# Long and short matmuls in pairs, and u's two halves summed by TensorE

## What was changed

Three things change. In `wide` (but not in the u stages) and in `experts_out` (but not in the last piece of the program) the eight matmuls of a piece come as long, long, short, short, long, long, short, short, where they came as long, short, four times. ScalarE copies the second half of u's bank to `ah` in fp32r, and a TensorE product of an fp32r identity with it, 214 columns, accumulates onto the first half in PSUM; VectorE's addition is gone, and GELU reads the bank. A bank is used again only after its GELU (`s_gelu`), and so the u tiles rotate over more banks. The identity is rounded once by ScalarE, and later transposes use it.

```diff
+    identr = at("identr", 72, [128, 128], F32R)
+    BY_ONE, BY_TWO = "hlhlhlhl", "hhllhhll"
+    def in_order(order):
+        seen = {"h": 0, "l": 0}
+        for a in order:
+            yield a, seen[a]
+            seen[a] += 1
-    def wide(e, g, q, X, dst, nt):
+    def wide(e, g, q, X, dst, nt, order=BY_TWO):
...
-        for j in range(4):
+        first, last = q == 0, q == KC // 4 - 1
+        for n, (a, j) in enumerate(in_order(order)):
             k = 4 * q + j
-            wh, wl = hi[:, j * 128:(j + 1) * 128], lo[:, j * 128:(j + 1) * 128]
-            e.matmul(both, wh, X.hl[:, :, k, 0:nt], start=(k == 0), stop=False, skip_group_check=True)
-            m = e.matmul(dst[:, 0:nt], wl, X.h[:, k, 0:nt], start=False, stop=(k == KC - 1), skip_group_check=True)
+            if a == "h":
+                m = e.matmul(both, hi[:, j * 128:(j + 1) * 128], X.hl[:, :, k, 0:nt], start=(first and n == 0),
+                             stop=(last and n == 7), skip_group_check=True)
+            else:
+                m = e.matmul(dst[:, 0:nt], lo[:, j * 128:(j + 1) * 128], X.h[:, k, 0:nt], start=False,
+                             stop=(last and n == 7), skip_group_check=True)
...
-    FOUR = 36
     def u_of(r, i):
-        return (0, 1, 6, 7)[i % 4] if r == 0 and i < FOUR else u_bank(r) + i % 2
+        n = RANGES[r][1] - RANGES[r][0]
+        if r == 0:
+            return (0, 1, 6, 7)[(i - n + 2) % 4]
+        if i < 2 or i >= n - 2:
+            return u_bank(r) + (i if i < 2 else i - n + 2)
+        return (4 - u_bank(r)) + (i - 2) % 4
...
-        e.copy(S_[:, i, :], bank[u_of(r, i)][:, TD:2 * TD]).then_inc(S("u_part"), 1)
+        e.copy(ah[:, i, :], bank[u_of(r, i)][:, TD:2 * TD]).then_inc(S("u_part"), 1)
-    def dve_u_sum(e, r, s):
-        i, left = divmod(s - 6, 4)
+    def pe_u_sum(e, r, s):
+        i, left = divmod(s - 5, 4)
...
-        e.tensor_tensor(S_[:, i, :], S_[:, i, :], bank[u_of(r, i)][:, 0:TD], ALU.add).then_inc(S("u_sum"), 1)
+        e.matmul(bank[u_of(r, i)][:, 0:TD], identr[:, :], ah[:, i, :], start=False, stop=True,
+                 skip_group_check=True).then_inc(S("u_sum"), 1)
...
-        e.activation(S_[:, i, :], S_[:, i, :], ACT.Gelu_apprx_tanh).then_inc(S("s_gelu"), 1)
+        e.activation(S_[:, i, :], bank[u_of(r, i)][:, 0:TD], ACT.Gelu_apprx_tanh).then_inc(S("s_gelu"), 1)
...
-        for j in range(4):
-            wh, wl = hi[:, j * 128:(j + 1) * 128], lo[:, j * 128:(j + 1) * 128]
+        for a, j in in_order(BY_TWO if g < NP - 1 else BY_ONE):
             b = bank[v_bank(r, f) + j]
...
-                if r == 0 and 4 <= i < FOUR + 2:
-                    e.wait_ge(S("u_sum"), i - 3)
-                elif i >= 2 and (r or i >= FOUR + 2):
-                    e.wait_ge(S("u_sum"), i0 + i - 1)
+                if r and i == 2:
+                    e.wait_ge(S("v_sum"), 8 * r)
+                if u_before(r, i) is not None:
+                    e.wait_ge(S("s_gelu"), i0 + u_before(r, i) + 1)
                 for q in range(4):
-                    wide(e, P_U[r] + 4 * i + q, q, XA, bank[u_of(r, i)], TD)
+                    wide(e, P_U[r] + 4 * i + q, q, XA, bank[u_of(r, i)], TD, BY_ONE)
                     if r == 0:
                         pe_choice(e, 64 + 4 * i + q)
+                    pe_u_sum(e, r, 4 * i + q)
                     pe_gates(e, r, 4 * i + q)
```

More of the change, by code:

```diff
@@ L134, in build @@
     ident = at("ident", 72, [128, 128])
+    identr = at("identr", 72, [128, 128], F32R)
+    eye = [ident[:, :], ident[:, :], identr[:, :].bitcast(F32), identr[:, :].bitcast(F32)]
     cst = at("cst", 72.5, [128, 8])
@@ L357, in pe_norm_turn @@
                 c = q * 512 + j * 128
-                m = e.transpose(bank[b][:, j * 128:(j + 1) * 128], norm_tmp[i][:, tb, c:c + 128], ident[:, :])
+                m = e.transpose(bank[b][:, j * 128:(j + 1) * 128], norm_tmp[i][:, tb, c:c + 128], eye[i])
             m.then_inc(S("ntr"), 1)
@@ L383, in pe_keep @@
         for _ in range(KEEP[i][n]):
-            a = warm if (i, n) == (0, 0) else ident
-            e.matmul(bank[b][:, 0:128], a[:, :], a[:, :], start=True, stop=True)
+            a = warm[:, :] if (i, n) == (0, 0) else eye[i]
+            e.matmul(bank[b][:, 0:128], a, a, start=True, stop=True)
     def pe_norm_first(e, i, b):
@@ L1117, in pe_choice @@
                 for i, a in enumerate((fl[4], fl[5], fl[7])):
-                    m = e.transpose(bank[4][:, i * 128:(i + 1) * 128], a[:, :], ident[:, :])
+                    m = e.transpose(bank[4][:, i * 128:(i + 1) * 128], a[:, :], eye[3])
                 m.then_inc(S("d_tr"), 1)
@@ L1346, in act_gates, with u_before @@
                   1.0 / 4096).then_inc(S("g_ev"), 1)
-    FOUR = 36
     def u_of(r, i):
-        return (0, 1, 6, 7)[i % 4] if r == 0 and i < FOUR else u_bank(r) + i % 2
+        n = RANGES[r][1] - RANGES[r][0]
[4 more added lines that the diff above has]
+        return (4 - u_bank(r)) + (i - 2) % 4
+    def u_before(r, i):
+        return max((b for b in range(i) if u_of(r, b) == u_of(r, i)), default=None)
     def act_u_part(e, r, s):
@@ L1427, in experts_out @@
         hi, lo = hiR[:, g % NQ, :], loR[:, g % NQ, :]
-        for j in range(4):
-            wh, wl = hi[:, j * 128:(j + 1) * 128], lo[:, j * 128:(j + 1) * 128]
+        for a, j in in_order(BY_TWO if g < NP - 1 else BY_ONE):
             b = bank[v_bank(r, f) + j]
[L1431 to L1435, removed]
+            if a == "h":
+                m = e.matmul(b[:, 0:2 * TD].rearrange("p (a t) -> p a t", a=2), hi[:, j * 128:(j + 1) * 128],
+                             hl[:, :, i, :], start=(i == 0), stop=False, skip_group_check=True)
+            else:
+                m = e.matmul(b[:, 0:TD], lo[:, j * 128:(j + 1) * 128], hl[:, 0, i, :], start=False,
+                             stop=(i == i1 - i0 - 1), skip_group_check=True)
+                if g == NP - 1 and j < 3:
+                    m.then_inc(S("v_end"), 1)
         m.then_inc(S("piece"), 1)
@@ L1545, in pe_end_turn @@
                 m = e.transpose(bank[y_bank(3, tb)][0:n, j * 128:(j + 1) * 128],
-                                yT[1][:, 4 + j, 128 * tb:128 * tb + n], ident[:, :])
+                                yT[1][:, 4 + j, 128 * tb:128 * tb + n], eye[3])
                 if j == 3:
@@ L1564, in pe_y_turn @@
                 m = e.transpose(bank[y_bank(f, tb)][0:n, j * 128:(j + 1) * 128],
-                                yT[f // 2][:, 4 * (f % 2) + j, 128 * tb:128 * tb + n], ident[:, :])
+                                yT[f // 2][:, 4 * (f % 2) + j, 128 * tb:128 * tb + n], eye[3])
             m.then_inc(S("y_tr"), 1)
@@ L1732, in pe_program @@
                     e.wait_ge(S("v_sum"), 8 * r)
+                    e.wait_ge(S("s_gelu"), i1 - 2)
                 elif f == 1:
-                    e.wait_ge(S("u_sum"), i1)
+                    e.wait_ge(S("s_gelu"), i1)
                     e.wait_ge(S("g_ev"), NG * (r + 1))
@@ L1743, in pe_program @@
                     experts_out(e, r, f, i)
+                    if f == 0:
+                        pe_u_sum(e, r, 4 * n + i)
                     for y in range(3):
@@ L1801, in act_program @@
         e.wait_ge(S("start_const"), 48)
+        e.wait_ge(S("ntr"), 16)
+        e.copy(identr[:, :], ident[:, :])
         for s in range(8 * NF):
@@ L1998, in dve_program @@
                     dve_v_sum(e, r - 1, P_U[r] - P_VV[r - 1] + s)
-                dve_u_sum(e, r, s)
                 dve_gates(e, r, s)
@@ L2005, in dve_program @@
                 split_lo(e, P_VV[r] + s + LA)
-                if s < 4:
-                    dve_u_sum(e, r, n + s)
                 dve_gated(e, r, s)
```

## What the kernel has to compute

```python
# first block: attention, then a gated feed-forward (w_up: 2048 x 11008, w_down: 5504 x 2048)
# second block: recurrent and gated mixing, then
def peer(x, w_q, sub_keys, expert_u, expert_v):      # 16384 experts of width 2048
    ...                                              # 8 heads choose 16 experts for every token
    def block(args):
        xt, it, gt = args
        u = jnp.take(expert_u, it, axis=0)
        act = jax.nn.gelu(jnp.einsum('td,tkd->tk', xt, u)) * gt
        v = jnp.take(expert_v, it, axis=0)
        return jnp.einsum('tk,tkd->td', act, v)
```

## Where the time went without the edit

| | |
|---|---|
| median of 3 runs | 2912.43 us (2911.45 to 2915.67) |
| the profiled execution | 2913.45 us, span 2912.0 us |
| TensorE (PE) busy | 2866.7 us, 98% of the span |
| VectorE (DVE) busy | 2069.3 us, 71% |
| ScalarE (ACT) busy | 1563.3 us, 54% |
| mean granted TensorE clock | 0.999 of full speed |
| long matmuls of `wide` (L304) | 3936, of which 2048 in the u stages |
| long matmuls of `experts_out` (L1431) | 2048 |
| DMA engines' busy share, 500 to 900 us | 0.55 |
| the same, 2780 to 2840 us (expert_v) | 0.92 |

### Its profile

The page is one execution under the profiler, slowest core; times in us unless marked ns, Lnnn a source line. Parts: engine busy times, 40 slices in busy tenths (PEclk is TensorE's granted clock), DMA queues, the critical chain, the costliest instruction groups (busy, mean ns, idle before and its releaser), DMA issues.

```text
span 2912.0 us, 45317 instructions
## 1 busy us (share of the span) xinstructions
PE 2866.7 (98%) x18442; PEld 2626.2 (90%) x18442; DVE 2069.3 (71%) x3151; ACT 1563.3 (54%) x2319; POOL 513.2 (18%) x348
## 2 busy tenths in 40 slices
PE   9999999999999999999999999999999999999998
PEld 8888888888888888899898899999999899999897
DVE  5566566666666445666689878988778987778986
ACT  4467755555555444577444556444556444556444
POOL 0011101111111000024110000443111343111631
PEclk9999999999999999999999999999999999999999
DMA  7544455555556554555654656898777898767994
GB/s 263 177 156 145 148 185 188 188 188 186 184 184 217 198 189 172 195 179 176 232 189 160 211 198 208 314 360 332 242 238 243 307 356 320 239 237 256 343 336 152
DMA packets 105658, 654.52 MB, mean 225 GB/s; under 512 B 12526, under 2 KB 13806, under 8 KB 37870
## 3 DMA queue, kind: packets, MB, share of 16 engines
q1 hardware_dynamic: 80684, 561.44, 54.9%
q0 software_dynamic: 24768, 90.19, 8.6%
HBM read 646.29 MB, written 4.19 MB: 223 GB/s over the span
## 4 chain that ended last, share of the span: by engine, by line
PE 82%; DVE 10%; ACT 3%; DMA 3%; issue 2%; SPq 0%; ACTq 0%; DVEq 0%
PE ps L304 26%; PE ps L305 13%; PE ps L1431 9%; PE ps L326 6%; PE ps L328 6%; PE ps L327 6%; PE ps L1433 4%; DVE loR L286 4%; PE ps L316 3%; PE ps L315 3%; PE ps L317 3%; DMA ring<-in_u_rows_dram,idx 2%; DVE ring L1492 1%; ACT hiR L278 1%; DVE hl L1413 1%
## 5 line engine op out<-in xcount | busy, mean ns | idle before, releaser
L286 DVE TENSOR_TENSOR loR<-raw,hiR 128x1024 fp32r<-128x1024 f32 x1017 | 1257.2, 1242 | 718.2 <-ACT hiR L278 715.3
L278 ACT CAST hiR<-raw 128x1024 fp32r<-128x1024 f32 x1026 | 1070.2, 1050 | 789.6 <-PE ps L305 261.3
L304 PE MATMUL ps<-XA,hiR 128*128 128x428 f32 (+1 forms) x3936 | 1316.0, 386 | 11.9 <-DVE loR L286 11.0
L305 PE MATMUL ps<-XA,loR 128*128 128x214 f32 (+1 forms) x3936 | 1070.6, 272 | 0.0
L304 PEld LDWEIGHTS ps<-XA,hiR 128*128 128x128 f32 x3936 | 739.5, 188 | 113.7 <-DVE loR L286 7.5
L305 PEld LDWEIGHTS ps<-XA,loR 128*128 128x128 f32 x3936 | 748.5, 190 | 0.6
L1431 PE MATMUL ps<-hl,hiR 128*128 128x428 f32 x2048 | 635.2, 372 | 10.3 <-DVE loR L286 10.1
L1433 PE MATMUL ps<-hl,loR 128*128 128x214 f32 x2048 | 535.4, 261 | 0.0
L1431 PEld LDWEIGHTS ps<-hl,hiR 128*128 128x128 f32 x2048 | 385.6, 188 | 32.5 <-issue 12.1
L1433 PEld LDWEIGHTS ps<-hl,loR 128*128 128x128 f32 x2048 | 391.2, 191 | 0.2 <-issue 0.2
L1471 POOL DMA_INDIRECT ring<-in_u_rows_dram,idx x86 | 135.9, 1580 | 621.6 <-DVE ring L1492 545.1
(11 more groups left out here) (309 smaller groups left out, 3336.2 us busy)
## 6 DMA issues: line engine op xcount, KB each, us to landing
raw<-in_u_dram SPq DMA_DIRECT2D x128, 1024.0 KB, 4.9
raw<-in_v_dram SPq DMA_DIRECT2D x128, 1024.0 KB, 7.2
raw<-in_w_up_dram SPq DMA_DIRECT2D x86, 1024.0 KB, 4.9
raw<-in_w_down_dram SPq DMA_DIRECT2D x43, 1024.0 KB, 4.8
raw<-in_w_in_qk_dram SPq DMA_DIRECT2D x32, 1024.0 KB, 4.9
raw<-in_w_out_dram SPq DMA_DIRECT2D x32, 1024.0 KB, 4.9
raw<-in_w_in_dram SPq DMA_DIRECT2D x24, 1024.0 KB, 4.9
raw<-in_w_in_v_dram SPq DMA_DIRECT2D x16, 1024.0 KB, 5.0
```

The lines of the kernel that those rows point to most:

```text
L278: e.copy(hiR[:, r:r + 2, :], raw[n % NR][:, q:q + 2, :]).then_inc(S("hi"), 1)
L286: e.tensor_tensor(loR[:, r:r + 2, :], raw[n % NR][:, q:q + 2, :], hiR[:, r:r + 2, :].bitcast(F32), ALU.subtract).then_inc(S("lo_pool" if p ...
L304: e.matmul(both, wh, X.hl[:, :, k, 0:nt], start=(k == 0), stop=False, skip_group_check=True)
L305: m = e.matmul(dst[:, 0:nt], wl, X.h[:, k, 0:nt], start=False, stop=(k == KC - 1), skip_group_check=True)
```

## A guess before measuring

The prediction took TensorE to bound the changed stages, by the pitch from one matmul's start to the next. Its terms, -15 -7 +13 -5 +1 = -13 us, gave 2899 us, range 2874 to 2927.

## Measured

About level: a run takes 0.41% more time than it did.

The changed kernel takes 2924.41 us (median of 7 runs, 2921.22 to 2929.72) against 2912.43 us (7 runs, 2903.47 to 2916.9): ratio 1.0041, 95% interval [1.0028, 1.0054], 12.0 us slower. The profiled execution has a span of 2928.2 us at a mean granted clock of 0.996, 16.2 us longer than the profiled one before.

What follows compares the result with a forecast made beforehand.

Steps and rivals of the forecast that it cites:

- TensorE's new waits on ScalarE's copy: TensorE would newly wait on ScalarE's copy, which has one tile's slack less: 1 us more.
- VectorE's relief: VectorE loses 128 additions of 0.37 us; of TensorE's 10.7 us of waits in the u stages, 5 us come back.
- The identity products at 0.105 us: In the u stages TensorE gains 128 matmuls of 214 columns at about 0.105 us: 13 us more.
- Order in w_in_qk and w_up: Half as many changes from long to short save 3.5 ns on each of 1888 pairs: 7 us less.
- Order in expert_v: Half as many changes from long to short save 7.5 ns on each of 2048 pairs: 15 us less.
- The way named for the other side: Surplus belongs to the long matmul itself, order changes nothing: 2921 us; slower by over 0.2% was given 0.31.

## Review

### Why the prediction was wrong

The forecast was 2899 us, range 2874 to 2927, faster at a chance of 0.50; the measured time is 2924.4 us, 12.0 us slower than before. The range holds it, the direction is wrong. Two terms of the sum failed: the gain of the new order in expert_v (15 us forecast, at most 3.2 measured), and TensorE's new waits on ScalarE's copy (1 us forecast, nearly 9 measured).

**The main cause.** The sum of u's halves was moved to the engine that bounds the kernel, and there it cost 20.4 us: with the product alone, in the old order, the kernel took 2932.5 us against 2912.1. Some 13 us are the products: in the second and third u stages, which TensorE fills without a gap (224.5 of 224.5 us busy in the second), each has grown by 4.4 us. Some 9 us are stalls: with the product four pieces later in the first range the kernel took 2915.8 us and not 2924.4. VectorE's relief gives some 3 us of this back. A gain of 7.0 us by the order (2905.0 us alone) makes up for a third of the 20.4.

**The identity products at 0.105 us, 13 us in all: right.** 42 of them take 4.4 us in the second u stage and again in the third, 0.105 us each. The kernel with the product four pieces later and the one without products (which leaves the low half's result out of u) differ by 14.4 us, products and two waits of 1.2 us for GELU together.

**TensorE's new waits on ScalarE's copy, "1 us": it was nearly 9 us, and the step that turned the sign beside the one on the order.** No row stood behind the 1 us. I had counted only how many slots the copy was ahead, and not what stands before it in ScalarE's fixed order. In the first u stage ScalarE waits 8.65 us for VectorE's routing decision before an exponential, and the copy waits behind it. The kernel before had the same wait (5.1 us, behind one of 6.3 us for VectorE's sum), but there TensorE waited only for the sum of the tile four back, and its idle time fell into pieces of 2.2 us at most. Now it stood twice for 5.2 us, and after each the granted clock was 0.50 (for 3.4 and 6.8 us). With the product four pieces later both parts went: 4.8 us of idle time and 4.0 us of busy time at the low clock, 8.8 us of the stage.

The Trainium skill, TensorE: Matmul & The Clock Gate, section "What's actually happening", says that the gate halves the array's clock to 1.2 GHz when it has been idle and grants 2.4 GHz again once it is busy. The trace agrees: 0.50 after the idle stretches of about 5 us, 1.00 again after 12 and 22 matmuls. The table at the head of the same page calls ScalarE's queue strictly first in, first out; the trace agrees here too, as the copy's source was complete in PSUM while ScalarE stood before the exponential.

**VectorE's relief, "5 us": 2.7 us by the first u stage, 3.6 us by the times** (2901.4 us without products against 2905.0 with the order alone). The view was right, the 5 us too high: of the u stages TensorE waits for low pieces in the first alone, and these waits fell from 10.7 to 8.1 us. The other two u stages didn't get shorter. The new banks changed with it, and no run separates their share.

**Order in w_in_qk and w_up, 7 us: right in size, in part by luck.** I had put 3.5 ns on each pair, 4.8 us in w_up (1376 pairs) and 1.8 us in w_in_qk (512). w_up became 6.5 us shorter, 4.7 ns a pair, and w_in_qk 0.3; the two misses cancel. TensorE in w_up, with the new order alone, start us, us, what:

```profile
599.85 0.63 PE L314 MATMUL ps<-XA,hiR 128*128 128x512 f32 x2
600.31 0.40 PE L317 MATMUL ps<-XA,loR 128*128 128x256 f32 x2
...
602.63 0.62 PE L314 MATMUL ps<-XA,hiR 128*128 128x512 f32 x2
```

Eight pairs take 2.78 us (599.85 to 602.63), 348 ns each, where 400 us over 2265 matmuls made 353 ns before.

**Order in expert_v, 15 us: wrong, and the largest term.** I took all of the surplus of 15 ns a pair for a cost of changing from long to short, of which half would go. The same view of an expert_v stage, with the new order alone:

```profile
2779.84 0.56 PE L1444 MATMUL ps<-hl,hiR 128*128 128x428 f32 x2
2780.24 0.37 PE L1447 MATMUL ps<-hl,loR 128*128 128x214 f32 x2
...
2782.31 0.57 PE L1444 MATMUL ps<-hl,hiR 128*128 128x428 f32 x2
```

Eight pairs take 2.47 us (2779.84 to 2782.31), 309 ns each, and before a pair took 309 to 310. The mean steps from start to start, over all matmuls of the first v stage: before, long to short took 210 ns and short to long 99. In the changed kernel the first long of a group takes 210, the second 196, the first short 99, the second 113. What the second long wins, 14 ns, the second short gives back. With the new order alone the three stages together won 3.2 us, of which 1.7 are less idle time. The surplus is thus not a toll for each change from long to short that fewer changes would save; what makes the last short matmul before a long one slower wasn't settled.

**The way named for the other side** (the order changes nothing, 2921 us) came within 4 us of the time, but by luck: the order did bring 7 us, and the stalls of nearly 9 us took them. For expert_v alone it was near the truth, as the order changed the pace of a pair there by 2 ns at most, of 310.

**The last v stage's 5.6 us** I don't count to the mechanism: in the profiled execution of the change VectorE waited 5.7 us for a gathered row, TensorE then 4.8 us for a low piece, and the granted clock fell to 0.52 from 2757 to 2764 us. In the profiles of four variants of the kernel (order alone, product alone, product later, no product) this stage took 217.0 to 219.2 us. It is of the size by which the profiled execution (+16 us) is above the median (+12). The other executions weren't profiled, so how often it happens isn't shown.

### What to carry to other kernels

Work moved to the bounding engine cost its full time here, even at 0.1 us apiece: relieve another engine that way only for as much as the bounding one waits for it, which the waits tell (10.7 us of 239 here, of which 2.7 came back). When the bounding engine is made to wait for a short instruction of another, look for the longest wait that stands before that instruction in its engine's program, not for the slack in slots; here two idle stretches of 5.2 us were each followed by 3 to 7 us at half clock, and ten idle stretches of 2.2 us at most, 10.7 us in all, by none. Leave several pieces of work between the source and its use: four more gave 8.6 us back here.

### What the runs showed of the hardware that I had not expected

- The pitch of a short matmul depends on its neighbours: at full clock one with 214 columns took 99 ns when a short one followed and 113 when it was the second of two and a long one followed; yet in strict alternation 99 with a long one behind it. The long one took 210 ns after a short, 196 after a long. The sum hardly changed for 428 and 214 columns, and fell by 1.4% for 512 and 256.
- With 512 columns in one stretch the pitch in w_down was 226 ns, 13 above the columns' 213. The Trainium skill, TensorE: Matmul & The Clock Gate, section "Back-to-back issue gap", gives N/2.4 + 2.5 ns, about 216 ns, for the isolated gap at full clock, and 131 ns as measured in a sustained stream of 512 columns. The measurement, with fp32r operands and a new stationary tile at every matmul, is longer than both and decides here.
